# Feed-forward: the order of the last up and down products on TensorE

## The diff under test

In the loop of TensorE's feed-forward program one iteration (two tiles) is dropped, and its work and that of the last round is written out behind the loop in another order: up product of tile 20, up product of tile 21, then the down products of tiles 19, 20 and 21. Before, the order was up 20, down 19, up 21, down 20, down 21. The programs of the other engines are untouched.

```diff
             up_pair(1, 1)
             down(0, 1, first=True)
-            with pe.Fori(0, (NJ - 2) // 2) as i:
+            with pe.Fori(0, (NJ - 4) // 2) as i:
                 for u in range(2):
 
                     up_pair(u, i * 2 + (u + 2), i * 2 + (u + 1))
                     down(u + 1, i * 2 + (u + 2))
+            up_pair(NJ - 2, NJ - 2, NJ - 3)
+            up_pair(NJ - 1, NJ - 1, NJ - 2)
+            down(NJ - 3, NJ - 2)
+            down(NJ - 2, NJ - 1)
             down(NJ - 1, NJ, last=True)
```

## What the kernel has to compute

```python
# first block, once per layer
u = _causal_dwconv(h @ ffn_w_up[l], ffn_conv_w[l], ffn_conv_b[l])
ua, uv = jnp.split(u, 2, axis=-1)
x = x + g_f * ((jax.nn.silu(ua) * uv) @ ffn_w_down[l])
# second block, twice per layer
def swiglu(x, w1, w3, w2):
    return (jax.nn.silu(x @ w1) * (x @ w3)) @ w2
```

## The kernel as it stood

| | us |
|---|---|
| median of 3 runs (lowest to highest) | 2470.25 (2466.27 to 2470.49) |
| profiled execution | 2470.47 |
| its span in the trace | 2468.7 |
| TensorE (PE) busy in the span | 2309.7 (94%) |
| VectorE (DVE) busy | 1537.2 (62%) |
| ScalarE (ACT) busy | 1058.4 (43%) |

### Profiler output for the unedited kernel

How to read it: one execution, slowest core, us unless ns; L and a number is a source line. 1 busy time by engine, 2 the same in 40 slices (tenths; PEclk the granted TensorE clock), 3 DMA queues, 4 the chain that set the end, 5 groups by cost and what they waited for, 6 DMA issues and landing times. The chain is left out here.

```text
span 2468.7 us, 36821 instructions
## 1 busy us (share of the span) xinstructions
PE 2309.7 (94%) x13910; PEld 1977.1 (80%) x13910; DVE 1537.2 (62%) x2867; ACT 1058.4 (43%) x1874; POOL 60.0 (2%) x73
## 2 busy tenths in 40 slices
PE   6999998999999999889999999989999999989998
PEld 3656776989976577778999899857998899757997
DVE  4787606676643563266766766684766766684765
ACT  2322334555533333354555545334554554334544
POOL 0000001200000000021000000000000000000000
PEclk8989998999999999999999999989999999989999
DMA  8745232445545532324544445313554455213542
GB/s 316 266 184 191 110 138 77 154 158 194 184 154 209 214 114 103 133 84 177 194 187 181 172 180 195 110 52 120 198 193 153 154 193 189 103 52 128 204 178 94
DMA packets 37892, 394.40 MB, mean 160 GB/s; under 512 B 4480, under 2 KB 5152, under 8 KB 6048
## 3 DMA queue, kind: packets, MB, share of 16 engines
q1 hardware_dynamic: 37440, 388.87, 42.5%
q10 hardware_dynamic: 352, 4.23, 0.4%
HBM read 392.00 MB, written 1.08 MB: 159 GB/s over the span
## 5 line engine op out<-in xcount | busy, mean ns | idle before, releaser
L1279 PE MATMUL bank<-h,ring 128*128 128x256 f32 x2048 | 477.7, 389 | 9.8 <-ACT h L1070 8.1
L1279 PEld LDWEIGHTS bank<-h,ring 128*128 128x128 f32 x2048 | 389.4, 193 | 99.0 <-issue 27.0
L708 DVE TENSOR_TENSOR ffn_w_lo<-ring,ffn_w_hi 128x2048 fp32r<-128x2048 f32 x126 | 288.8, 2292 | 165.4 <-ACT ffn_w_hi L657 165.3
L578 PE MATMUL bank<-ffn_hh,ffn_w_hi 128*128 128x512 f32 x1408 | 362.1, 399 | 13.3 <-DVE ffn_hh L838 11.0
L578 PEld LDWEIGHTS bank<-ffn_hh,ffn_w_hi 128*128 128x128 f32 x1408 | 257.1, 191 | 66.1 <-issue 9.2
L630 PE MATMUL bank<-ffn_g_hi,ffn_w_hi 128*128 128x256 f32 x1056 | 299.3, 283 | 6.1 <-DVE ffn_g_lo L753 6.1
L630 PE MATMUL bank<-ffn_g_lo,ffn_w_hi 128*128 128x256 f32 x1056 | 298.8, 283 | 0.0
L630 PE MATMUL bank<-ffn_g_hi,ffn_w_lo 128*128 128x256 f32 x1056 | 298.8, 283 | 0.0
L657 ACT ACTIVATE ffn_w_hi<-ring 128x2048 fp32r<-128x2048 f32 x126 | 239.8, 1903 | 0.8
L630 PEld LDWEIGHTS bank<-ffn_g_hi,ffn_w_hi 128*128 128x128 f32 x1056 | 202.7, 192 | 7.4 <-issue 7.4
L630 PEld LDWEIGHTS bank<-ffn_g_lo,ffn_w_hi 128*128 128x128 f32 x1056 | 202.7, 192 | 0.0
(11 more groups left out here) (275 smaller groups left out, 3219.2 us busy)
## 6 DMA issues: line engine op xcount, KB each, us to landing
ring<-w_in SPq DMA_DIRECT2D x244, 1536.0 KB, 6.4
work<-cs_between ACTq DMA_DIRECT2D x2, 2048.0 KB, 9.5
x<-x_in SPq DMA_DIRECT2D x1, 1024.0 KB, 15.1
mem<-mem_in SPq DMA_DIRECT2D x1, 1024.0 KB, 4.9
y_out<-x SPq DMA_DIRECT2D x4, 256.0 KB, 2.5
con<-con_in SPq DMA_DIRECT2D x1, 801.0 KB, 6.9
par<-par_in SPq DMA_DIRECT2D x2, 302.0 KB, 15.5
work<-pos_in SPq DMA_DIRECT2D x2, 128.0 KB, 6.1
```

Source lines behind the costliest of these rows:

```text
L578: pe.matmul(up_out(j, half, False), w_hi[:, j % 2, c0:c0 + P], hh[:, k, :, :], start=k == 0, stop=False)
L708: dve.tensor_tensor(w_lo[:, j % 2, UP], ring[:, (base + j) % RING, UP], w_hi[:, j % 2, UP], ALU.subtract).then_inc(S(tag + "_up_lo"), 1)
L1279: m = pe.matmul(ps[0:m_rows, 0:T], tile(t0 + k, base)[:, 0:m_rows], rhs, start=k == 0, stop=k == len(src) - 1 and kind != "uk")
```

## Timing with the edit

New time over old: 1.0070, so slower.

The changed kernel takes 2485.14 us (median of 6 runs, 2483.44 to 2491.97); the kernel before, measured beside it, 2469.91 us (6 runs, 2466.27 to 2471.36). The ratio is 1.0070, with a 95% interval of 1.0056 to 1.0084: slower by about 17 us (0.0070 x 2469.91). The medians differ by 15.2 us.

The account below looks back on a forecast made before the run. The prediction took TensorE to bound the feed-forwards; 4 x 1.9 + 2 x 1.5 = 10.6 us would be added to its waits for the last gate, about 17 us in place of 6.1, giving 2481 us, between 2475 and 2487.

Parts of the forecast that it names:

- the second down product of cover: Before the last down product: two down products instead of one after tile 21's up product, yet no more cover for its gate.
- 4 x 1.9 + 2 x 1.5 = 10.6 us: Wait for tile 21's gate: 1.9 us later in four feed-forwards without convolution, about 1.5 us in two with it.
- The term with convolution: Last gate in feed-forwards with convolution: VectorE already waited some 0.75 us for both copies, so about 1.5 us added, twice.
- The sum: Ends of the six feed-forwards: 10.6 us added on the path, a wait of about 17 us in place of 6.1.
- would add: Last down product: a longer wait could lower its granted clock and add to the loss; no size given.
- its term for the wait: TensorE's wait for the last gate, ahead of the last down product: 10.6 us added over six feed-forwards.
- The way to the other side: Feed-forward ends: if down 19 and its splits come early enough, the six waits vanish and the time is 2464 us.

## Looking back

### Why the prediction missed the size

**What the loss is.** In the changed order the gate of tile 21, the last one, on which the last down product waits, starts about 1.8 us later behind the product that releases ScalarE (1.2 us later with convolution), because two weight splits on ScalarE and VectorE have slid in ahead of it. They reuse the buffer of tile 19 and must wait for the down product of tile 19, which the change put behind the up product of tile 21. With buffers of their own for those weights and the order otherwise as changed, the kernel took 2460.20 us, 0.9958 of the kernel before. With the old order, but the splits held back until the up product was done, it took 2491.61 us, 1.0083 of it. So the place of the splits makes the loss, and not the order on TensorE. Of the 16.7 us that the trace shows as lost at the ends of the feed-forwards, 9.6 us are this longer wait, and 7.1 us are TensorE's clock, which fell to about half behind it.

**The steps that held.** The prediction said that TensorE's only gap near a feed-forward's end was the wait for the last gate, that the splits would move into the chain of that gate, and that this would outweigh the second down product of cover. The trace shows each: ScalarE idle for 5.53 us with the finished up product before it, then 1.06 us of split, then the copies. ScalarE and VectorE keep the order of their programs; the copies stand behind the split, and so they wait with it. The Trainium skill ("TensorE: Matmul & The Clock Gate", section "Step-by-step: what each phase is for") says that TensorE alone among the engines reorders, and only its weight loads; the copies that did not pass the waiting split agree. The prediction also held that the weights for the up product of tile 21 would be there in time, and no wait for them appeared.

**The size of the wait.** Forecast were 4 x 1.9 + 2 x 1.5 = 10.6 us. Measured is 15.6 in place of 6.1 us of wait, 9.5 us more: 1.80 each without convolution (2.50 less 0.70) and 1.17 each with it (2.81 less 1.64). The term with convolution was too large: VectorE waits there for two copies, which were put at 0.75 us, a figure that the row named for it does not show, and take 1.02 us, so that more of the split hides behind them.

**The step that failed.** The sum took the last down product as unchanged in length, as TensorE's work was unchanged. That the clock might fall was named, but as something that "would add", without a price in the sum. It fell in five of six feed-forwards and cost 7.1 us in all: in the last feed-forward the granted clock was 0.55 behind the longer idle time, and the stretch from the gate to the end of the read-out went from 4.47 to 5.97 us. With 18 otherwise useless matmuls in the wait, the gate as late as before them, these stretches were back at 27.46 us in all (34.60 with the change, 27.47 before it), and the kernel took 2481.89 us, 1.0038 of the kernel before, where the change has 1.0070. So 9.6 us of wait and 7.1 us of clock make 16.7 us, against the 17 us of the ratio and 15.2 us between the medians. The forecast 2481 us lacks the 7.1 us, and its term for the wait is 1.1 us too large, which hides a small part of that. The measured median of 2485.14 us lies in the range given (2475 to 2487); the ratio on the 2470.25 us known then gives 2487.5 us, just above it. Where it falls inside, the width of the range is to be thanked and not the sum.

The trace of the kernel before had rows that bear on this (columns: stretch, its length, busy us of TensorE, weight loads, VectorE, ScalarE and GpSimd with counts, granted clock, DMA share, GB/s; the first stretch starts 1.5 us ahead of the end of a wait of TensorE, the others at the end of one):

```profile
2113.00:2118.00 5.00, 3.52 (x8) 2.87 (x9) 4.03 (x10) 1.44 (x3) 0.00 (x0) 0.54 0.00 0
1713.20:1716.70 3.50, 2.79 (x7) 1.88 (x7) 3.50 (x8) 3.47 (x8) 0.76 (x1) 0.62 0.46 197
1619.90:1623.40 3.50, 3.50 (x16) 3.09 (x17) 3.43 (x10) 0.00 (x0) 0.00 (x0) 1.00 0.66 281
```

In the mixer behind the fifth feed-forward, where TensorE waits 3.62 us for a norm, the granted clock was 0.54. Behind a wait of 1.99 us ahead of an up product, with another gap of 0.70 us in the stretch, it was 0.62, but behind one of 2.43 us in a mixer 1.00, and behind the gaps of 0.70 and 1.64 us ahead of the last down products also 1.00. So in these rows the length of a gap alone did not decide, and a new gap of 2.5 to 2.8 us deserved a term with a chance.

**The way to the other side.** The prediction gave 2464 us for the case in which the splits come early enough for the second down product to hide the gate. The change as it stands did not bring that about; the buffers of their own did, at 2460.20 us.

**What stays open.** Why one of the six waits, of 2.51 us, did not lower the clock while others of 2.50 and 2.51 us did. Also, outside the ends of the feed-forwards the spans of six traces differ by up to 6 us, and no run here explains that.

### What to carry to other kernels

Before work is moved on one engine, look for every wait of the other engines on the moved work, above all waits for a buffer to come free: an engine that runs its program in order holds back everything behind such a wait, also steps whose inputs are long there. A double buffer by parity ties tile j to tile j - 2, and one extra buffer for the last tile turned this change from a loss of 17 us into a gain of 10. And a new gap on TensorE is priced with what follows it: here five of the six longer waits were each followed by 1.2 to 1.5 us of a lowered clock, 7.1 us in all beside the 9.6 us of the wait.

### What the runs showed of the hardware

Gaps of 0.70 to 1.64 us ahead of the last down product left the granted clock at 1.00 in all six feed-forwards of the kernel before. Gaps of 2.50 to 2.88 us, in the changed kernel and in the one with the late split, were followed by last down products at a lowered clock in ten of twelve cases; the two that stayed fast were the same, third feed-forward. The price was 1.2 to 1.5 us each time, on a product of some 3 us. With 18 matmuls in the gap whose result nobody needs, the idle time was 0.35 to 0.66 us, and all six last down products ran at a granted clock of 1.00.
